# A decoder layer on eight cores: filler banks from a table, a later centred product, and weights laid out by partition

### What does this kernel compute?

```python
mod = silu(c) @ ada_w + ada_b      # shift, scale, gate for the mixer and for the FFN
h = x * (1 + scale_m) + shift_m
z = h @ w_in                       # 3584 columns: conv gates 3 x 512, q, k, v, g 4 x 512
y_conv = bg * conv3(cg * xin)      # three taps along the sequence
y_ret = silu(g) * groupnorm(retention(rotary(q), rotary(k), v))   # 4 heads, chunks of 128
x = layernorm(alpha * x + gate_m * (concat(y_conv, y_ret) @ w_out))
h = x * (1 + scale_f) + shift_f
x = layernorm(alpha * x + gate_f * ((silu(h @ w_gate) * (h @ w_up)) @ w_down))
```

### What was edited?

The fillers' banks come from a table: x transposes go through banks 0 to 3, the h2 transposes through banks 0 to 3, 5 and 6, and the others alternate between 4 and 7; each waits for the last filler of its own bank, and new waits guard the banks shared with the projections and the retention. The layernorm's centred product is issued behind the next glu where a gu stands next. The host lays ada_w, w_in and gate/up out so that one partition's part of a load is contiguous, and gate and up come in one transfer. The bias rows of the two gates are loaded at two times with a semaphore each; a few waits, `gated` and one x1_norm move within the loop.

```diff
         c = conv(4 + n)
-        F[n] = [[c[0]], x(2, 4 * n - 8, 4 * n - 6), [c[1]] + x(2, 4 * n - 6, 4 * n - 4), ada(n - 1) + [c[2]]]
+        F[n] = [[c[0]] + x(2, 4 * n - 8, 4 * n - 7), x(2, 4 * n - 7, 4 * n - 5), [c[1]] + x(2, 4 * n - 5, 4 * n - 4), ada(n - 1) + [c[2]]]
     for n in (4, 5, 6, 7):
...
     return F
+
+
+def filler_banks(items):
+
+    B = {("x", 16 + dc): dc % 4 for dc in range(8)}
+    B.update({("x", 24 + dc): dc for dc in range(4)})
+    B["c1", 4] = 0
+    B.update({("h2", g): (2, 3, 2, 3, 0, 1, 2, 3)[g] for g in range(8)})
+    B.update({("h2", 8 + g): (6, 6, 6, 6, 5, 6, 5, 6)[g] for g in range(8)})
+    k = 0
+    for it in items:
+        if it not in B:
+            B[it] = (4, 7)[k % 2]
+            k += 1
+    return B
 def ffn_order():
...
     c_d = din("c_l", [128, 8])
-    adaw_d = din("ada_w", [D, 6 * D])
+    adaw_d = din("ada_w_l", [128, 12, 8, 512])
     adabT_d = din("ada_bT", [128, 48])
     adabg_d = din("ada_bg", [2, D])
-    win_d = din("w_in", [D, NIN])
+    win_d = din("w_in_l", [128, 7, 8, 512])
     convw_d = din("convw_l", [128, 12])
...
     ln1bT_d = din("ln1_bT", [128, 8])
-    wg_d = din("w_gate", [D, DFF])
-    wu_d = din("w_up", [D, DFF])
+    wgu_d = din("w_gu_l", [NFC, 128, 2, 8, 128])
     wd_d = din("w_down", [DFF, D])
...
     out_d = nc.dram_tensor("out", [S, D], F32, kind="ExternalOutput").ap()
-
-    adaw_v = adaw_d.rearrange("(kc p) n -> p kc n", p=128)
-    win_v = win_d.rearrange("(kc p) n -> p kc n", p=128)
-    wg_v = wg_d.rearrange("(kc p) n -> p kc n", p=128)
-    wu_v = wu_d.rearrange("(kc p) n -> p kc n", p=128)
     A = Arena(nc, 207 * 1024)
...
     wgu += [A.alloc([2, 8, 128], BF16, at=X0 + 4096 * i) for i in range(3)]
-    adab = [A.alloc([8, 1024], BF16, at=at) for at in (Y0 + 8192, Y0 - 16384)]
+    adab = [A.alloc([2, 8, 512], BF16, at=at) for at in (Y0 + 8192, Y0 - 16384)]
     adal = [A.alloc([8, 512], BF16, at=at) for at in (G0, Y0 - 8192)]
...
     names = (
-        "d_c d_abT d_idf d_idb d_lnT d_gates d_mask d_x d_rope0 d_rope1 d_wst d_ln "
+        "d_c d_abT d_idf d_idb d_lnT d_gate0 d_gate1 d_mask d_x d_rope0 d_rope1 d_wst d_ln "
         "d_xt0 d_xt1 d_wgu0 d_wgu1 d_wgu2 d_wgu3 d_wgu4 d_wgu5 d_wgu6 d_out0 d_out1 d_out2 d_out3 d_wd0 d_wd1 "
...
         ITEMS = [it for n in range(NIT) for place in FILL[n] for it in place]
-        POS = {it: i for i, it in enumerate(ITEMS)}
+        BANK = filler_banks(ITEMS)
+        LAST = {}
+        PREV = {}
+        for it in ITEMS:
+            PREV[it] = LAST.get(BANK[it], ("none",))
+            LAST[BANK[it]] = it
         def ring(it):
-            return (4, 7)[POS[it] % 2]
+            return BANK[it]
         P, LOADS = ffn_order()
...
         def wcount(li):
-            return 32 * (li // NW + 1 if li < len(LOADS) - 3 else 1)
+            return 16 * (li // NW + 1 if li < len(LOADS) - 3 else 1)
         def pair(p):
...
                 for kc in range(8):
+                    if j == 0 and i == 4 and kc == 4:
+                        e.wait_ge(s["dve_h"], 8)
                     ins = e.matmul(ps[bk], lhsT=win[:, j, kc, cc * 128:(cc + 1) * 128], rhs=hT[tb % 2][:, kc, :],
...
                 for half in range(2):
-                    mod_columns(adab[i][:, :, half * 512:(half + 1) * 512], 0, VEC_COL[2 * blk + half])
+                    mod_columns(adab[i][:, half, :, :], 0, VEC_COL[2 * blk + half])
             e.wait_ge(s["dve_mod"], 2)
...
                 x_group(dc, dc)
-            def ring_free(i):
-
-                it = ITEMS[i - 2] if i >= 2 else ("none",)
+            def left(it):
+
                 if it[0] == "x":
...
                 bk = ring(it)
-                ring_free(POS[it])
+                left(PREV[it])
+                if it in (("x", 16), ("x", 17), ("x", 18), ("x", 19)):
+                    e.wait_ge(s["act_sg"], it[1] - 15)
+                if it in (("x", 24), ("x", 25)):
+                    e.wait_ge(s["dve_rb"], 16)
+                if it in (("x", 26), ("x", 27)):
+                    e.wait_ge(s["act_sg"], 8)
+                if it in (("h2", 0), ("h2", 1)):
+                    e.wait_ge(s["act_sg"], NT - 1)
+                if it in (("h2", 4), ("h2", 5)):
+                    e.wait_ge(s["dve_rb"], 2 * NT)
+                if it in (("h2", 6), ("h2", 7)):
+                    e.wait_ge(s["act_sg"], NT)
+                if it == ("h2", 8):
+                    e.wait_ge(s["act_rn"], 4 * NT)
+                if it == ("h2", 12):
+                    e.wait_ge(s["act_yT"], NT)
                 if it[0] == "x":
...
                     e.wait_ge(s["act_h"], 8 * (it[1] // 4))
-                    if it[1] == 4:
-                        e.wait_ge(s["dve_h"], 8)
                     proj_conv(0, it[1], bk).then_inc(s["pe_c1"], 1)
...
             for t in range(4):
+                if t == 0:
+                    e.wait_ge(s["act_cs"], 5)
                 proj_first(t, 1, t).then_inc(s["pe_qk"], 1)
...
                 if t == 2:
-                    e.wait_ge(s["dve_u"], 5)
-                if t == 3:
                     e.wait_ge(s["dve_yc"], 5)
...
                 if n >= 4:
-                    e.wait_ge(s["act_h"], 8 * (n // 4))
+                    e.wait_ge(s["act_h"], {4: 16, 8: 18}.get(n, 8 * (n // 4)))
                     e.wait_ge(s["dve_rb"], 2 * n)
...
                     e.wait_ge(s["act_sg"], n)
+                    if n == 8:
+                        e.wait_ge(s["act_h"], 20)
+                    if n == NT - 1:
+                        e.wait_ge(s["act_h2"], 4)
                     proj_tok(n, 2, s["pe_vg"])
...
                 if a == 0:
-                    ring_free(len(ITEMS))
-                    ring_free(len(ITEMS) + 1)
-                    e.wait_ge(s["act_yT"], NT)
+                    left(LAST[4])
+                    left(LAST[5])
                 if a == 1:
-                    e.wait_ge(s["act_rn"], 4 * NT)
+                    left(LAST[6])
+                    left(LAST[7])
                 p = AUXL[a - 2] if a >= 2 else ("none",)
...
                 qk_evac(n - 1)
-                if n >= 13:
+                if 13 <= n < 15:
                     x1_norm(2 * n - 26)
...
                     fill(it)
+                if n == 15:
+                    x1_norm(4)
                 if n >= 2:
...
                         G, half = (G_m, blk - 4) if blk < 6 else (G_f, blk - 10)
-                        if j == 0:
-                            e.wait_ge(s["d_gates"], 32)
+                        if j in (0, 6):
+                            e.wait_ge(s["d_gate%d" % (j // 6)], 16)
                         hs = slice(half * 512, (half + 1) * 512)
...
                     rotate(2 * n, n, 0)
+                gated(before_vg)
+                if n >= 4:
                     rotate(2 * n + 1, n, 1)
...
                         fill(it)
-                gated(before_vg)
                 if 12 <= n < 15:
...
                                        op0=ALU.mult, op1=ALU.add).then_inc(s["dve_last"], 1)
-            for p in P[3:]:
+            centre = None
+            for i, p in enumerate(P[3:]):
                 if p[0] == "gu":
...
                         stats(R[n], l2[n % 2], s["dve_bn2"], s["dve_mv2"], n)
-                        if n < NT - 1:
-                            center_x2(n)
+                        centre = n
+                if centre is not None and centre < NT - 1 and (p[0] == "gu" or P[i + 4][0] == "dn"):
+                    center_x2(centre)
+                    centre = None
             center_half(NT - 1, 0)
...
             def ada_load(w, sem, blk):
-                e.dma_start(out=w, in_=adaw_v[:, :, blk * 512:(blk + 1) * 512]).then_inc(sem, 16)
+                e.dma_start(out=w, in_=adaw_d[:, blk, :, :]).then_inc(sem, 16)
             for i, blk in enumerate(ADA_FIRST):
-                e.dma_start(out=adab[i], in_=adaw_v[:, :, blk * 1024:(blk + 1) * 1024]).then_inc(d_ada[2 + i], 16)
+                e.dma_start(out=adab[i], in_=adaw_d[:, 2 * blk:2 * blk + 2, :, :]).then_inc(d_ada[2 + i], 16)
             for j in range(7):
-                e.dma_start(out=win[:, j, :, :], in_=win_v[:, :, j * 512:(j + 1) * 512]).then_inc(d_win[j], 16)
+                e.dma_start(out=win[:, j, :, :], in_=win_d[:, j, :, :]).then_inc(d_win[j], 16)
             e.memset(mone, -1.0)
...
                     e.wait_ge(s["pe_gu"], 2 * a_done[2, 1, 3])
-                e.dma_start(out=wgu[w][:, 0, :, :], in_=wg_v[:, :, fc * 128:(fc + 1) * 128]).then_inc(d_wgu[w], 16)
-                e.dma_start(out=wgu[w][:, 1, :, :], in_=wu_v[:, :, fc * 128:(fc + 1) * 128]).then_inc(d_wgu[w], 16)
+                e.dma_start(out=wgu[w], in_=wgu_d[fc, :, :, :, :]).then_inc(d_wgu[w], 16)
             def head_rstd(n):
...
             e.wait_ge(d_win[5], 16)
+            e.dma_start(out=G_m, in_=adabg_d[0:1, :].partition_broadcast(128)[:, 0, :]).then_inc(s["d_gate0"], 16)
```

(10 more changed lines are left out.)

### What does the profiler show before the change?

One profiled execution on the slowest core, in us unless ns is written; L12 is line 12 of the kernel. 1 busy time (PEld: TensorE's weight loads), 2 busy tenths in 40 slices (PEclk: granted clock), 3 DMA queues, 4 the chain that ended last, 5 costly groups with the idle time before them and its releaser, 6 DMA issues.

```text
span 857.5 us, 13007 instructions; the slowest of 8 cores (854.9 to 857.5 us)
## 1 busy us (share of the span) xinstructions
PE 785.1 (92%) x4360; PEld 395.5 (46%) x4360; DVE 439.6 (51%) x746; ACT 222.5 (26%) x391; POOL 325.3 (38%) x333
## 2 busy tenths in 40 slices
PE   0378999998999988999999999999999999999983
PEld 0334445555454544444554444444444444444661
DVE  0037454755687755457468854311224422277856
ACT  1021344435433544522531100011110011122320
POOL 4002235763654653312245500122320035476734
PEclk9689999999999999999999999999999999999997
DMA  9999988670102391249979940257462039965212
GB/s 180 176 161 206 209 189 175 121 135 15 68 26 75 103 144 50 74 77 102 119 89 146 151 58 1 43 81 98 57 92 24 1 44 148 104 94 104 99 75 98
DMA packets 108959, 85.98 MB, mean 100 GB/s; under 512 B 79712, under 2 KB 95328, under 8 KB 108896
## 3 DMA queue, kind: packets, MB, share of 16 engines
q0 software_dynamic: 94640, 39.33, 42.1%
q1 hardware_dynamic: 14256, 45.83, 16.7%
HBM read 116.08 MB, written 8.39 MB: 145 GB/s over the span
## 4 chain that ended last, share of the span: by engine, by line
PE 83%; DVE 5%; DMA 5%; issue 3%; POOL 2%; ACT 1%; DVEq 0%; another core or an unknown queue 0%; POOLq 0%; ACTq 0%
PE ps L605 35%; PE ps L632 18%; PE ps L364 9%; PE ps L373 7%; DMA arena<-w_in 5%; PE ps L443 5%; PE ps L381 3%; PE ps L450 1%; PE ps L358 1%; DVE arena L985 1%; PE ps L495 1%; DVE arena L913 1%; DVE arena L928 1%; DVE arena L870 0%; DVE arena L863 0%
## 5 line engine op out<-in xcount | busy, mean ns | idle before, releaser
L605 PE MATMUL ps<-arena 128*128 128x512 bf16 (+1 forms) x1520 | 308.9, 364 | 2.5 <-DVE arena L1037 2.5
L605 PEld LDWEIGHTS ps<-arena 128*128 128x128 bf16 x1520 | 148.3, 98 | 158.6 <-issue 3.0
L632 PE MATMUL ps<-arena 128*128 128x512 bf16 x704 | 156.2, 382 | 2.9 <-DVE arena L1037 2.9
L1037 DVE TENSOR_TENSOR arena<-ps,arena 128x512 bf16<-128x512 f32 (+1 forms) x95 | 61.1, 648 | 162.4 <-PE ps L605 147.7
L789 ACT ACTIVATE arena<-ps 128x512 f32<-128x512 f32 (+1 forms) x95 | 53.4, 564 | 321.4 <-PE ps L605 321.3
L632 PEld LDWEIGHTS ps<-arena 128*128 128x128 bf16 x704 | 69.1, 98 | 86.1 <-issue 5.5
L364 PE MATMUL ps<-arena 128*128 128x512 bf16 x384 | 90.0, 384 | 8.5 <-DMA arena<-w_in 4.4
L1249 POOL TENSOR_TENSOR arena<-arena 128x1024 bf16<-128x1024 f32 x22 | 52.0, 2365 | 99.3 <-PE ps L632 99.2
L1184 POOL DMA_DIRECT2D arena<-w_gate x37 | 34.5, 931 | 142.0 <-PE ps L605 136.3
L373 PE MATMUL ps<-arena 128*128 128x512 bf16 x384 | 88.0, 383 | 0.0
L1083 DVE TENSOR_TENSOR arena<-ps,arena 128x512 f32<-128x512 f32 x64 | 43.8, 690 | 46.4 <-PE ps L632 46.4
(11 more groups left out here) (89 smaller groups left out, 795.8 us busy)
## 6 DMA issues: line engine op xcount, KB each, us to landing
arena<-x SPq DMA_DIRECT2D x32, 512.0 KB, 5.3
arena<-w_down SPq DMA_DIRECT2D x22, 512.0 KB, 5.8
arena<-w_gate POOLq DMA_DIRECT2D x37, 256.0 KB, 6.1
arena<-w_up POOLq DMA_DIRECT2D x37, 256.0 KB, 7.7
arena<-ada_w POOLq DMA_DIRECT2D x8, 1024.0 KB, 10.8
arena<-w_in POOLq DMA_DIRECT2D x7, 1024.0 KB, 64.8
out<-arena SPq DMA_DIRECT2D x14, 512.0 KB, 2.7
arena<-ada_w POOLq DMA_DIRECT2D x2, 2048.0 KB, 30.8
```

Of the source, the lines that this page charges most:

```text
L605: ins = e.matmul(ps[pb + gu][:, 0:ncol], lhsT=wgu[w][:, gu, kc, :], rhs=h2T[b][:, kc, cs], start=(kc == 0), stop=(kc == 7))
L632: ins = e.matmul(ps[pb + half], lhsT=aT[:, tb, fi, t * 128:(t + 1) * 128], rhs=wd_s[:, fi, half * 512:(half + 1) * 512], start=(fi == 0), ...
L1037: e.tensor_tensor(out=aT[:, b, fi, cs], in0=ps[2 * (k % 2) + 1][:, 0:ncol], in1=sgate[k % 4][:, 0:ncol], op=ALU.mult).then_inc(s["dve_a"], 1)
```

### How long did it take before?

| what | value |
|---|---|
| time, median of 3 runs | 862.01 us (859.28 to 862.45) |
| the profiled execution: time, span | 859.0 us, 857.5 us |
| TensorE (PE) busy, whole span | 785.1 us, 92% |
| 0 to 20 us: PE busy, DMA rate | 0.32 us, 180 GB/s |
| 20 to 48 us: PE busy, granted clock, DMA rate | 9.74 us, 0.63, 172 GB/s |
| 300 to 420 us: PE busy, granted clock | 111.57 us, 0.99 |
| 400 to 800 us: PE busy | all of it, clock 1.00 |
| 800 to 830 us and 830 to 857 us: PE busy | 27.46 us and 13.56 us, clock 1.00 and 0.80 |
| software queue (converting loads), whole span | 94640 packets, 39.33 MB, 42.1% of the span |
| the same, 3 to 48 us | 3585 packets, 5.72 MB, 84.4% of the stretch |
| packets under 512 B, of all queues | 79712 of 108959 |

### Faster or slower?

Change in run time: +0.75%.

The changed kernel takes 865.98 us (median of 5 runs) against 860.68 us before, a ratio of 1.0075 with a 95% interval of 1.0048 to 1.0102: slightly slower. The profiled execution took 865.98 us, its span is 864.4 us. The forecast was 850 us. Times in this document are medians over the executions in which no core ran at a lower clock than the others, and ratios compare such executions alone.

What follows compares the result with a forecast made beforehand. The prediction took TensorE's waits as the bound: for loads at the start, output banks in the middle, the centred product at the end. Sum: 862 - 4 - 4 - 4 = 850 us, range 842 to 858.

Steps and rivals of the forecast that it cites:

- the start: TensorE's wait for first weight loads: longer runs save at most 6 us of 44 us; taken as -4 us.
- the middle: TensorE's waits for the two-bank ring (3.1, 2.3, 0.9 us) mostly go with separate transpose banks, plus shorter waits: -4 us.
- the end: Moving the centred product behind the gate product saves 1.3 us, about as much in two earlier pauses; clock uncounted: -4 us.
- 23 ns: Estimated loss per packet of the converting queue, from 109 GB/s at 416 B and 150 GB/s at 1.6 KB.
- the strongest way to the other side: At the start, long runs crowd out x; convolutions start some 10 us later, giving 866 us; chance of slower 0.05.
- Gate and up: Four fifths of the packets are these weights, but TensorE is busy throughout from 400 to 800 us: no gain.

### Why was the prediction wrong?

The forecast was a gain of 12 us, to 850 us: 4 at the start, 4 in the middle, 4 at the end. The kernel became 0.75% slower (1.0048 to 1.0102 of before). The main cause is one: the DMA engines take turns between the weights' queue and x's queue packet by packet, and the longer runs of ada_w and w_in took x's share of the bytes. TensorE began on the second x block 25.8 us later, and this outweighed some 19 us gained elsewhere. With the original layout of these two weights put back, and all else of the change kept, the kernel took 840.36 us, 0.9768 of before; with their new layout alone, before became 1.0256 times as long.

**The start, forecast -4 us, measured +25.8 us. This is the step that failed.** It took a fixed cost of each packet as the limit, worked out 23 ns from two mean rates, and turned fewer packets into faster loads. Two things were wrong.

First, the rate hardly depends on the length. While the converting queue (GpSimd's loads of the weights) has the engines to itself, 40 to 60 us, the kernel before moves weights, w_in above all, in packets of 1.0 KB, and the changed kernel, with its weight loads held back until the first x block is in, in packets of 7.6 KB (packets, MB, share of 16 engines' time in the stretch; first before, then that kernel):

```profile
q0 software_dynamic: 3169, 3.20, 113.9%
```

```profile
q0 software_dynamic: 437, 3.30, 99.0%
```

That is 160 against 165 GB/s, 3% for a seventh of the packets. The forecast had divided the bytes by the share of time that the packets took. By that reckoning the two stretches come out at 140 and 167 GB/s, just as 23 ns a packet would have it; but a share of 113.9% says that the short packets' times overlap on the engines, so most of what was counted as cost is not lost. Over the whole start there was nothing to gain: 8.07 MB were moved from 3 to 46 us before, 7.64 MB after. What caps the rate near 165 GB/s landed, about 330 GB/s read, was not tried. The Trainium skill, "DMA: Bandwidth & Descriptors", section "Bandwidth", gives a core about half its memory domain's bandwidth, around 358 GB/s, when both cores of the domain stream; the traces stay below that (350 GB/s read at the most in stretches of 10 us up to 100 us, where a converting load reads two bytes for each that lands) and do not show whether it is the limit.

Second, the order of arrival was left out of the sum, though it was named: that the long runs crowd out x stood in the text as the strongest way to the other side, with 866 us, but with a chance of 0.05 for slower. The mechanism was the right one; that 866 us is also the time that came is luck, since it stood for convolutions 10 us later against 8 us of gains (which adds up to 864), and the trace has 25.8 us against 19. The trace of before could have told more. Its two queues moved 460 and 458 packets from 10 to 20 us: turns by packet, whatever a packet holds. The diff makes the weights' packets several times as long and leaves x's at 4 KB. So x must fall to a fifth of the bytes, and 2 MB of x at a fifth of some 180 GB/s is past 50 us, where it landed. The rule of the Trainium skill, page "DMA: Bandwidth & Descriptors", section "Queues, rings and completion order", that each engine goes round the queues at the granularity of packets, agrees: 190 to 191 packets of the two queues after the change, 989 to 988 with the runs cut to 2 KB. That a packet of the profile is a packet in the sense of the Trainium skill, no run shows.

That it is the length and not the place in memory is shown by 16 unused floats behind each 512: the same layout by partition in runs of 2 KB took 843.43 us, with x there at 15.30 us. That it is the order and not a slowness of long runs is shown by letting x ahead: with the first block ahead the convolutions started at 49.53 us instead of 63.98, and TensorE waited 19.22 us at the second block (861.7 us); with both ahead no second wait for x was left, and 8.2 us of waiting for the held-back w_in took its place (851.25 us).

**The middle, forecast -4 us, measured about -13 us.** The mechanism was right: the waits of the output product and of the FFN's transposes for the two PSUM banks that all fillers shared (3.1, 2.3 and 0.9 us) all but went. The size was off, because the forecast counted most of these three waits and little else. From 100 to 437 us TensorE's idle time before was about 15 us in many waits, the longest 1.3 us, and some 5 us are left; in addition the granted clock between 300 us and the first gate/up product was 0.96 before and 1.00 in the changed kernel with the original layout of ada_w and w_in. In that kernel the stretch between the last two chunks' transposes of q and k took 19.14 us instead of 23.97, the largest single gain. How the gain divides between the table and the smaller moves beside it was not tried.

**The end, forecast -4 us, measured -6.0 us in the trace.** With the later centred product alone the kernel took 853.74 us, 4.8 us below the 858.5 us of before on the same chip. Two pauses of 1.45 and 1.09 us went, that of 2.95 us fell to 1.53 us, which is 4.0 us as forecast. The rest is the clock that the forecast left uncounted: the last 28 matmuls took 7.89 us before and 6.20 us after the shorter pause. Before, the granted clock fell from 1.00 to 0.50 some 1 us after they had begun and was back at 1.00 from about 843 us on, so that about eight of them, not half as the forecast said, ran at the lower level; after, it was 1.00 throughout.

**Gate and up, forecast nothing, right.** The converting queue's share of the span fell from 42.1% to 27.3%, and the 347.2 us in which TensorE is busy throughout took as long as before.

The parts do not add up exactly: the layout alone costs 22 us and the rest alone gains 19.5 us, which would leave +2.5 us where +5.3 us was measured. Where the rest comes from stays open: the wait for the second x block, which bears most on it, differs between the cores of one execution by more than that (3.2 to 10.7 us in the changed kernel).

### What carries over to other kernels?

Where two queues load at once, longer runs in one are a change of priority before they are a change of speed: count the packets of each queue in the stretch, and give each the bytes of its packets in turn. What the first instruction in program order waits for must not be in the queue with the shorter packets; let it ahead, or keep the other's runs short. Look for the same collision further on, since a wait that is cured at one load is paid at the next if that load meets the same packets.

### What did the runs show of the hardware?

- The DMA engines took turns between two queues packet by packet, regardless of length: 460 to 458 at 2.0 KB of weights, 989 to 988 at 1.0 KB, 190 to 191 at 15.0 KB, and 218 to 217 with some 7 KB in one queue and 0.2 KB in the other.
- Converting loads of the weights moved 160 GB/s in packets of 1.0 KB and 165 GB/s in packets of 7.6 KB. The packets' times added up to 113.9% and 99.0% of 16 engines' time: the short ones overlap, and a cost per packet worked out from such shares is too high.
- Laid out by partition or not, runs of the same order read nearly alike: the padded layout's kernel (843.43 us) came within about 3 us of the original layout's (840.36 us).
- After a pause of 2.95 us TensorE ran for 1 us at the full clock of 2.4 GHz and only then, in the midst of its matmuls, at 1.2 GHz (granted clock 0.50 from 839.6 to about 843 us, weight loads some 427 ns apart); after a pause of 1.53 us the clock stayed at 1.00 and the 28 matmuls took 6.20 us, 221 ns each.
